# Inverse of a 64 x 64 unit system: the second group of four chunks moved to the other half of the partitions

## What was changed

Before, both groups of four chunks worked within the half of the partitions of their head (operands and results in half `1 - h`). After, group 1 (chunks 4 to 7) keeps `X`, `Q` and `Y` in half `h`: its START and COLS go from one half of the partitions to the other, its TRAN stays in half `h`. A table `INV_GAPS` names the parts of each of the 24 gaps of a unit, the two groups at different phases; where the first two parts of a gap are one of each group (the second a START or COLS of group 1), their matmuls are issued alternately. The strip of `G` that VectorE copied into `Y` for group 1 now goes through 8 extra matmuls with the identity into PSUM and one VectorE copy. Every semaphore of the inverse exists once per group. The chain reads `Y` and writes `XB` in the changed half for chunks 4 to 7.

```diff
-QUARTER_INV = [[2, 1, 2, 1, 2, 0], [2, 1, 2, 1, 2, 0], [2, 1, 1, 1, 2, 0], [2, 1, 1, 1, 2, 0]]
...
+START, COLS, TRAN = range(3)
+INV_GAPS = [
+    [(0, START, 0)], [(0, START, 1)], [(1, START, 0)], [(1, START, 1)], [(1, COLS, 0)], [(1, TRAN, 0), (1, TRAN, 1)],
+    [(2, START, 0), (1, COLS, 1)], [], [(2, COLS, 0), (2, START, 1)], [(2, TRAN, 0)], [(2, TRAN, 1)], [(3, START, 0), (2, COLS, 1)],
+    [(3, COLS, 0), (3, START, 1)], [(3, TRAN, 0)], [(3, TRAN, 1)], [(4, START, 0), (3, COLS, 1)], [],
+    [(4, COLS, 0), (4, START, 1), (4, TRAN, 0)],
+    [(4, TRAN, 1)], [(5, START, 0), (4, COLS, 1)], [], [(5, TRAN, 0), (5, START, 1)], [], [(5, TRAN, 1)]]
...
+COPY_GAPS = [[] for _ in INV_GAPS]
+for _x, _gap in enumerate(INV_GAPS):
+    for _k, _what, _g in _gap:
+        if _what == START:
+            COPY_GAPS[_x if _x % 6 == 5 else _x + 1].append((_k, _g))
...
+                def ready(k, what, g):
+                    if what == START:
                         if k == 0:
                             pe.wait_ge(S["sc_free"], v * 4 + 4)
                         elif k == 1:
-                            pe.wait_ge(S["iq"], v * 12 + g + 1)
+                            pe.wait_ge(S["iq1" if g else "iq0"], v * (LV_INV + 1) + 1)
                         else:
-                            pe.wait_ge(S["ixy"], v * 10 + 2 * (k - 2) + g + 1)
...
+                            pe.wait_ge(S["ixy1" if g else "ixy0"], v * LV_INV + k - 1)
+                    elif what == COLS and g:
+                        pe.wait_ge(S["it1_ready"], 2 * (v * LV_INV + k))
+                    else:
+                        pe.wait_ge(S["iq1" if g else "iq0"], v * (LV_INV + 1) + k + 1)
                         if k == 1:
-                            pe.wait_ge(S["y0"], v + 1)
...
+                            pe.wait_ge(S["y1" if g else "y0"], v + 1)
+
+                def pair(k, what, g, i):
+
+                    c, m, at = 4 * g + i, 1 << k, 32 * i
+                    cc = slice(c * 64, c * 64 + 64)
+                    for h in range(2):
+                        p, q = half_of(1 - h), half_of(h if g else 1 - h)
+                        if what == START:
+                            mm = pe.matmul(packed(IV[g][q if k else p, at:at + 32], m), G[p, gs_at(c, h):gs_at(c, h) + 64],
+                                           first(r_X[p, cc] if k else ident64[p, :], m), start=True, stop=True)
...
+                        elif what == COLS:
+                            mm = pe.matmul(packed(IV[g][p, 128 + at:160 + at], m), Y[q, cc], first(r_Q[q, k % 2, cc], m),
                                            start=True, stop=True)
...
+                        else:
+                            mm = pe.matmul(packed(IV[g][q, 256 + at:288 + at], m), r_Q[q, k % 2, cc], second(Y[q, cc], m),
+                                           start=True, stop=True)
...
+                    if what == START and g and k == 1:
+                        for h in range(2):
+                            p, q = half_of(1 - h), half_of(h)
+                            mm = pe.matmul(IV[1][q, 256 + at:288 + at], ident64[p, :], second(G[p, gs_at(c, h):gs_at(c, h) + 64], 1),
+                                           start=True, stop=True)
...
+                parts = INV_GAPS[gap]
+                together = parts[:2] if len(parts) > 1 and parts[1][1:] in ((START, 1), (COLS, 1)) else parts[:1]
+                for part in together:
+                    ready(*part)
+                for i in range(4):
+                    for part in together:
+                        pair(*part, i)
+                for part in parts[len(together):]:
+                    ready(*part)
+                    for i in range(4):
+                        pair(*part, i)
...
-                        pe.matmul(XB[half_of(1 - h), 0:64], G[r, g:g + 64], r_VT[r, c * RC:(c + 1) * RC], start=True, stop=False)
+                        pe.matmul(XB[at(c, h), 0:64], G[r, g:g + 64], r_VT[r, c * RC:(c + 1) * RC], start=True, stop=False)
...
-                    mm = pe.matmul(XB[s, 0:64], AR[r, c * P:c * P + 64], M[r, :], start=False, stop=True)
+                    mm = pe.matmul(XB[at(c, h), 0:64], AR[r, c * P:c * P + 64], M[r, :], start=False, stop=True)
...
-                    mm = pe.matmul(XB[s, 64:128], Y[s, cc], r_xs[s, :], start=True, stop=True)
+                    mm = pe.matmul(XB[s, 64:128], Y[at(c, h), cc], r_xs[at(c, h), :], start=True, stop=True)
...
-                    for a in range(2):
-                        own(V.copy_predicated(y[:, a], umask[s, None, :].to_broadcast([64, 4, 32]), n[:, a]))
...
+                    own(V.copy_predicated(y, umask[s, None, :].to_broadcast([64, 4, 32]), n))
...
+                    if k == 1 and g:
+                        V.copy_predicated(second(r_Y[v % 2][:, 256:512], 1).rearrange("p (c a) m -> p c (a m)", c=4),
+                                          umask[:, None, :].to_broadcast([P, 4, 32]),
+                                          IV[1][:, 256:384].rearrange("p (c x) -> p c x", c=4)).then_inc(S["y1"], 1)
```

More of the change, by code:

```diff
@@ L27 @@
 LV_INV = 5
-INV_PARTS = 6 * LV_INV
 ARENA = 19760
@@ L34 @@
 PROJ_K, PROJ_R, PROJ_V, PROJ_Z = range(4)
-QUARTER_INV = [[2, 1, 2, 1, 2, 0], [2, 1, 2, 1, 2, 0], [2, 1, 1, 1, 2, 0], [2, 1, 1, 1, 2, 0]]
[L37 to L40, removed]
+START, COLS, TRAN = range(3)
[5 more added lines that the diff above has]
+    [(4, TRAN, 1)], [(5, START, 0), (4, COLS, 1)], [], [(5, TRAN, 0), (5, START, 1)], [], [(5, TRAN, 1)]]
+assert sum(len(x) for x in INV_GAPS) == 6 * LV_INV
+COPY_GAPS = [[] for _ in INV_GAPS]
[3 more added lines that the diff above has]
+            COPY_GAPS[_x if _x % 6 == 5 else _x + 1].append((_k, _g))
 BANK0 = [(m, v) for v in range(SEQ // TB * RP) for m in "krv"]
@@ L277, in build @@
         r_ksq r_tbm r_rs r_scan r_dec k_used r_rk r_arbk v_tr v_tok bk_tr bkt sc_ready sc_free
-        h_rst x_set q_set y0 iq_ready iq ixy_ready ixy ch_x ch_xs ch_yv ch_u ch_us ch_z ch_m ch_pm y_ready y_sb r_sig r_var r_done""".split()
+        h_rst x_set q_set y0 y1 iq0_ready iq1_ready iq0 iq1 ixy0_ready it1_ready ic1_ready ixy0 ixy1 ch_x ch_xs ch_yv ch_u ch_us ch_z ch_m ch_pm y_ready y_sb r_sig r_var r_done""".split()
         S = {n: ctx.enter_context(nc.semaphore(n)) for n in names}
@@ L751, in scores @@
                 pe.wait_ge(S["bkt"], v)
-                pe.wait_ge(S["ixy"], v * 2 * LV_INV)
+                inverse_done(v)
                 for c in range(NCH):
@@ L759, in scores, with inverse_done, invert @@
                             mm.then_inc(S["sc_ready"], 1)
-            def invert(v, n0, n1):
+            def inverse_done(n):
+                pe.wait_ge(S["ixy0"], n * LV_INV)
+                pe.wait_ge(S["ixy1"], n * LV_INV)
+            def invert(v, gap):
                 G, Y = r_Gs[v % 2], r_Y[v % 2]
[L765 to L771, removed]
+                def ready(k, what, g):
+                    if what == START:
                         if k == 0:
@@ L774, in invert @@
                         elif k == 1:
-                            pe.wait_ge(S["iq"], v * 12 + g + 1)
+                            pe.wait_ge(S["iq1" if g else "iq0"], v * (LV_INV + 1) + 1)
                         else:
-                            pe.wait_ge(S["ixy"], v * 10 + 2 * (k - 2) + g + 1)
-                        for c, h, r, cc, at in each:
-                            mm = pe.matmul(packed(IV[g][r, at:at + 32], m), G[r, gs_at(c, h):gs_at(c, h) + 64],
-                                           first(r_X[r, cc] if k else ident64[r, :], m), start=True, stop=True)
@@ L781, in invert @@
[L781 to L784, removed]
-                        if k == 1:
-                            pe.wait_ge(S["y0"], v + 1)
[L787 to L792, removed]
-                                           start=True, stop=True)
-                        mm.then_inc(S["ixy_ready"], 1)
+                            pe.wait_ge(S["ixy1" if g else "ixy0"], v * LV_INV + k - 1)
[3 more added lines that the diff above has]
+                        pe.wait_ge(S["iq1" if g else "iq0"], v * (LV_INV + 1) + k + 1)
+                        if k == 1:
+                            pe.wait_ge(S["y1" if g else "y0"], v + 1)
@@ new lines, in pair @@
+                def pair(k, what, g, i):
[6 more added lines that the diff above has]
+                                           first(r_X[p, cc] if k else ident64[p, :], m), start=True, stop=True)
+                            if i == 3 and not (g and k == 1):
+                                mm.then_inc(S["iq1_ready" if g else "iq0_ready"], 1)
+                        elif what == COLS:
+                            mm = pe.matmul(packed(IV[g][p, 128 + at:160 + at], m), Y[q, cc], first(r_Q[q, k % 2, cc], m),
+                                           start=True, stop=True)
+                            if i == 3 and g:
+                                mm.then_inc(S["ic1_ready"], 1)
+                        else:
```

(73 more changed lines are left out.)

## The computation

```python
def rwkv7_scan(r, w, k, v, kk, a):
    def step(state, inp):
        rt, wt, kt, vt, kkt, at = inp
        sa = jnp.einsum("bhvk,bhk->bhv", state, -kkt)
        state = (state * wt[:, :, None, :] + sa[..., None] * (kkt * at)[:, :, None, :]
                 + vt[..., None] * kt[:, :, None, :])
        return state, jnp.einsum("bhvk,bhk->bhv", state, rt)
    xs = tuple(jnp.moveaxis(z, 1, 0) for z in (r, w, k, v, kk, a))
    _, y = lax.scan(step, jnp.zeros((b, h, n, n), F32), xs)
    return jnp.moveaxis(y, 0, 1)
...
y, z, v_first = rwkv7_mixer(h, ...)
out = (y * jax.nn.silu(z)) @ rw_w_out[j]
res = res + gate[:, None, :] * rms_norm(out, post_g[layer])
```

## The kernel as it stood

| what | before |
|---|---|
| time, median of 3 (lowest to highest) | 3513.66 us (3507.13 to 3515.06) |
| the profiled execution's own time | 3519.59 us |
| its span | 3517.8 us |
| TensorE matmuls busy | 3287.1 us (93%) |
| TensorE weight loads busy | 1993.8 us (57%) |
| VectorE busy | 1604.8 us (46%) |
| ScalarE busy | 1313.9 us (37%) |
| chain that ended last, by engine | PE 79%, DVE 11%, ACT 4%, DMA 3% |
| mean granted TensorE clock | 0.972 |

### One profiled run, no edit

The page is one execution under the profiler, slowest core; times in us unless marked ns, Lnnn a source line. Parts: engine busy times, 40 slices in busy tenths (PEclk is TensorE's granted clock), DMA queues, the critical chain, the costliest instruction groups (busy, mean ns, idle before and its releaser), DMA issues.

```text
span 3517.8 us, 80470 instructions
## 1 busy us (share of the span) xinstructions
PE 3287.1 (93%) x35338; PEld 1993.8 (57%) x35338; DVE 1604.8 (46%) x3443; ACT 1313.9 (37%) x2492; POOL 222.4 (6%) x345
## 2 busy tenths in 40 slices
PE   2899999999999978999999999999999999999998
PEld 1455565456455534666666566656566656566663
DVE  7245254435534544444554344455244455344432
ACT  0333344333433344333444233454233354234332
POOL 0010001010001000000000000000000000000000
PEclk8899999999999988999999999999999989999999
DMA  8231322222234131112011212112211111121111
GB/s 335 73 97 49 118 87 86 91 86 66 73 97 121 49 103 38 40 39 63 26 51 56 91 39 63 33 39 66 82 45 56 46 33 63 62 68 40 39 55 50
DMA packets 275861, 247.53 MB, mean 70 GB/s; under 512 B 16252, under 2 KB 251960, under 8 KB 272952
## 3 DMA queue, kind: packets, MB, share of 16 engines
q1 hardware_dynamic: 273208, 233.99, 21.0%
q0 software_dynamic: 2304, 8.39, 0.7%
HBM read 217.17 MB, written 25.18 MB: 69 GB/s over the span
## 4 chain that ended last, share of the span: by engine, by line
PE 79%; DVE 11%; ACT 4%; DMA 3%; issue 2%; SPq 1%; DVEq 0%; ACTq 0%; another core or an unknown queue 0%
PE bank L693 21%; PE bank L547 15%; PE bank L662 10%; PE bank L779 4%; PE bank L792 4%; PE bank L788 3%; PE bank L544 3%; DVE xm L1573 3%; PE bank L576 2%; DVE arena L1637 2%; PE bank L704 2%; DMA xm<-in_ada_w 2%; PE bank L834 1%; DVE arena L1647 1%; PE bank L824 1%
## 5 line engine op out<-in xcount | busy, mean ns | idle before, releaser
L693 PE MATMUL bank<-xm,wring 128*128 128x512 f32 x2048 | 934.5, 605 | 0.8 <-ACT arena L1116 0.8
L693 PEld LDWEIGHTS bank<-xm,wring 128*128 128x128 f32 x2048 | 383.8, 192 | 475.4 <-issue 462.3
L547 PE MATMUL bank<-arena,wring 128*128 128x512 f32 x1280 | 580.0, 593 | 12.9 <-ACT xm L981 5.1
L547 PEld LDWEIGHTS bank<-arena,wring 128*128 128x128 f32 x1280 | 231.1, 190 | 257.0 <-issue 245.9
L662 PE MATMUL bank<-wring,yT 128*128 128x512 f32 x776 | 338.4, 597 | 11.4 <-DVE yT L1696 5.4
L1162 ACT COPY arena<-bank 128x256 f32<-128x256 f32 x256 | 96.4, 377 | 443.1 <-PE bank L792 443.1
L662 PEld LDWEIGHTS bank<-wring,yT 128*128 128x128 f32 x776 | 147.6, 191 | 198.2 <-issue 181.8
L1852 POOL COPY r_Q<-ident 128x512 f32<-128x512 f32 x160 | 98.1, 613 | 1993.6 <-PE bank L792 1991.6
L1677 DVE COPY arena<-bank 128x64 f32<-128x64 f32 x256 | 57.3, 224 | 352.2 <-PE bank L824 346.4
L792 PE MATMUL bank<-arena,r_Q 64*64 64x32 f32 x5120 | 203.4, 223 | 0.0
L779 PE MATMUL bank<-arena 64*64 64x32 f32 x5120 | 192.2, 222 | 1.2 <-DVE arena L1661 1.1
(11 more groups left out here) (278 smaller groups left out, 5102.8 us busy)
## 6 DMA issues: line engine op xcount, KB each, us to landing
wring<-in_rw_w_rkvz SPq DMA_DIRECT2D x128, 512.0 KB, 4.0
wring<-in_ev_w_in SPq DMA_DIRECT2D x96, 512.0 KB, 5.4
xm<-in_ada_w SPq DMA_DIRECT2D x16, 1536.0 KB, 12.0
wring<-in_ev_w_out SPq DMA_DIRECT2D x32, 512.0 KB, 5.3
wring<-in_rw_w_out SPq DMA_DIRECT2D x32, 512.0 KB, 5.3
layer_input<-arena SPq DMA_DIRECT2D x4, 2052.0 KB, 7.7
wring<-layer_input SPq DMA_DIRECT2D x16, 513.0 KB, 7.0
xm<-in_x POOLq DMA_DIRECT2D x16, 512.0 KB, 5.4
```

Of the source, the lines that this page charges most:

```text
L547: mm = pe.matmul(pj[:, :], w[:, k, :], hT[:, k, 1:1 + TB], start=(k == 0), stop=(k == KC - 1))
L693: mm = pe.matmul(bank[1 if m == PROJ_Z else 0][:, :], w[:, k, :], xmv[MIX_OF[m]][:, k, :], start=(k == 0), stop=(k == KC - 1))
```

## On the chip

The kernel needs nearly the same time, 0.22% less.

| | before | after |
|---|---|---|
| median time of 20 runs each | 3519.46 us | 3510.07 us |
| ratio (95% interval) | | 0.9978 (0.9969 to 0.9987) |
| span of the profiled execution | 3517.8 us | 3517.4 us |

The change makes the kernel 0.22% faster, about 8 us; 47 us were forecast. The two profiled executions differ by 0.4 us only, since that of after is the slowest of its 20 runs (3519.22 us). So what follows reads from the traces where in a unit time was gained and lost, and takes the size of a whole difference from the ratio.

A forecast was written before the change was run, and what follows sets the result against it. TensorE was taken to bound the recurrent layer: 3.3 us a unit saved, 0.5 taken back, about half of the remaining 2.8 eaten by emptier gaps, so 1.45 kept, 45 us over 31 units; forecast 3467 us, range 3432 to 3503.

The forecast's parts named there:

- TensorE bounds the layer, so work saved there counts until a gap gets emptier than the copy it hides: Recurrent layer, late in the run: the only large wait of TensorE's matmuls is 24.6 us, so saved TensorE work should count.
- Eight joint pairs at 0.61 us for 1.02 save 3.3 us a unit: Gaps with parts of both groups: 32 alternating records at 19 ns take 0.61 us, not 1.02, eight times a unit.
- Eight new matmuls take back 0.5 us: Matmuls bringing the strip into PSUM: they cost 0.5 us a unit, leaving at most 2.8 us of saving.
- Emptier gaps eat about half; 1.45 us a unit remain: Gaps too empty to fill the chain's 0.7 us round leave TensorE waiting; 1.45 us a unit kept, 45 us over 31 units.
- The VectorE strip copies are worth little: Two fewer VectorE strip copies against one new: worth little, since few waits are left.
- The way to slower, that groups of different phase would not overlap: New matmuls (0.5 us) and emptier gaps (about 1.1 us) become pure loss, 31 times 1.6 us, giving 3563 us; slower: chance 0.08.

## Looking back

### Why the prediction was wrong

**The main cause.** TensorE computes the inverses in the gaps of a dependent chain, while VectorE copies the chain's last product; a unit has 24 such gaps, in four quarters of six, and after each quarter TensorE does projections, which do not wait for the chain. The inverse of a unit has 30 parts of 8 matmuls. The new table puts eight of the thirty into the last gap of a quarter, which had held none. There the projections follow, no wait of the chain hides anything, and a part costs nearly its full time. Moving eight parts to those gaps in the old kernel, with nothing else changed, made it 52 us slower (3572.1 against 3520.0 us, ratio 1.0152, 1.0134 to 1.0171). That eats what the four quadrants (each of these matmuls uses one 64 x 64 corner of the array) and emptier gaps bring: 2.98 us a unit gained inside the quarters, 2.73 lost at three of their ends and 0.14 at the fourth, the unit's.

**TensorE bounds the layer, so work saved there counts until a gap gets emptier than the copy it hides.** This read too much from the absence of waits. A gap whose work just fills the chain's round (a product, VectorE's copy of it, the next product: 0.66 us) shows no wait, and yet its work is not what sets its length. Leaving out three quarters of the matmuls of five parts changed nothing clear of the noise inside the quarters (3510.8 us against 3510.1) and took away 39 us at their ends (3473.3 us), at a matmul busy share of 92% in both. The Trainium skill, in Perfetto Trace Analysis, section Identifying the Most-Contended Engine, says that matmul busy share is no good measure of how close a kernel is to roofline and points to the share of FLOPs reached and of weight loads. The trace shows the two shares far apart: 93% by matmuls before, 57% by weight loads.

**Eight joint pairs at 0.61 us for 1.02 save 3.3 us a unit.** The rate was right and more: a pair of parts, one of each group, issued alternately took 0.46 us. The worth was less. With the parts of every gap issued one after the other, and the four quadrants kept, the kernel took 24 us more, 0.6 us a unit in the trace. At a quarter's end that order cost nearly nothing (1.12 us for 48 records against 1.07), since parts in different quadrants overlap even in sequence. The overlap is what the Trainium skill's TensorEngine Tiling (Array Packing), section Key Properties, describes: different tiles can load weights and multiply in parallel; 14 ns a record in the pairs, against some 33 in two quadrants, agrees.

**Eight new matmuls take back 0.5 us.** The gap with them rose from 0.88 to 1.19 us, 0.31: a little less.

**Emptier gaps eat about half; 1.45 us a unit remain.** This is the step that failed: not half but most was eaten. The weight loads were busy 68 us less, about 2.2 us a unit over 31 units (an estimate from the two pages), not far below the 2.8 forecast as left; but their waits for the chain's copies rose by 1.8 us a unit. The step priced gaps with too little work at half, and had no term for the eight parts that left the inner gaps and went where nothing hides them: at three of the quarters' ends the time rose by 2.7 us a unit. In the traces 0.11 us a unit remained; by the ratio it is 8 us in all, some 0.3 us a unit. That the kernel came out faster, as forecast, is the small rest of two amounts that nearly cancel, and does not bear the step out. (45 us below the 3513.66 us of before would also be 3469 and not 3467; that decides nothing.)

**The VectorE strip copies are worth little.** Nothing speaks against it: VectorE's busy time is 1604.8 us before and 1606.3 after, and TensorE's wait for the chain's first copy is 24.6 us in both. No run took the copies apart.

**The way to slower, that groups of different phase would not overlap,** did not happen; at 14 ns a record they do.

What stays open: no run had the change with its quarters' ends empty, so what it could bring then is not measured. The end of the second quarter (gap 11) grew by 0.96 us though its pair issues in 0.45. A quarter of a microsecond of that is where the gaps are cut: between TensorE's own records it grew by 0.71. In 6 of 30 units, too, two records of the pair start over 0.3 us apart, and the trace names only "issue" for it; in each of the runs with matmuls left out, at the ends or inside, one unit had such a hole. What makes the holes was not found.

### What to carry to other kernels

Where an engine fills the gaps of a dependent chain, price each gap as the larger of the chain's round and the work in it, and price work where the chain pauses at nearly its full time. A schedule that fills exposed places to empty hidden ones gives back what a faster inner loop gains, so write down where every moved piece goes. No waits and a matmul busy share over 90% do not show that work is on the path; leaving out the same bit of it in two places does.

### What the runs showed of the hardware

TensorE overtakes between quadrants by itself. In the changed kernel with the parts of a gap issued one after the other, a matmul of the second part began at 2170.57 us and the next of the first part at 2170.61, though all of the first came ahead in the program. The Trainium skill's TensorE: Matmul & The Clock Gate, section The mechanism, has weight loads pulled ahead where row groups differ, but matmuls in program order from start to end; by the starts in this trace, matmuls in other quadrants interleave too (the ends are modelled and show nothing), and the measurement decides. So alternating by hand brought 0.05 us at a quarter's end, where 48 records followed each other, and its worth of 24 us lies inside the quarters, where it gained 0.83 us a unit; that the chain's next product is let through sooner there is an argument, not shown by a run.

The two starts, matmuls of that run:

```profile
2170.38 0.40 PE L808 MATMUL bank<-r_Q,arena 64*64 64x32 f32 x8
2170.57 0.25 PE L803 MATMUL bank<-arena 64*64 64x32 f32 x2
2170.61 0.23 PE L808 MATMUL bank<-r_Q,arena 64*64 64x32 f32 x2
```
